# Late modulation as multiply-and-sum on VectorE in the first projection and the down product, instead of TensorE products in the scan

## The diff under test

Each late value is one dot product of silu(c) with one column of `ada_w`. The weights are laid out transposed: 128 partitions hold 128 columns, and 1024 numbers along the free axis are the rows. One `tensor_tensor_reduce` of VectorE multiplies such a row by silu(c), which now lies along the free axis of every partition, sums it, and starts from `ada_b`: 128 late values at once.

- TensorE makes the row of silu(c) for all partitions with eight products against the identity, ahead of everything else, and ScalarE copies it out of banks 0 and 1 (`cond_rows`).
- 24 of the 32 multiply-and-sums (g1, sh2, sc2) are in the first projection: SP loads twelve pairs of 1 MB into two halves of ring slot 0, after blocks 6 and 7 and ahead of block 8, which takes that slot when all 24 are done. A pair's load waits until the pair two places earlier is used up. VectorE takes them between the convolutions and keys, in the order of the diff.
- The other 8 (g2) are between the last convolution tap of the feed-forward and the residual additions behind the down product; SP loads their 4 MB after block 13, when the output product has ended.
- The pieces, turns and copies go from the scan, with their waits and DMAs. The roots of the key sums move to r and the first half of `four`, since `late_ada` was their place; ScalarE's first copy into r therefore waits for the last reciprocal of the keys.

```diff
+LATE_PAIRS = 12
+COND_TURNED = 1
@@ sync
             for b in range(W_OUT):
...
+                if b == W_OUT - 1:
+                    for n in range(LATE_PAIRS):
+                        if n < 2:
+                            sp.wait_ge(S("mod_rows"), N_ADA)
+                        else:
+                            sp.wait_ge(S("late_made"), 2 * (n - 1))
+                        sp.dma_start(late_ada[n % 2].rearrange("p n k -> p (n k)"), dram["late_ada"][n])\
+                            .then_inc(S("late_ada%d" % (n % 2)), 16)
+                    sp.wait_ge(S("late_made"), 2 * LATE_PAIRS)
                 load_block(sp, b)
...
-            for n in range(2 * STEPS):
-                sp.wait_ge(S("mod_rows"), N_ADA + n)
-                for lane in range(KD // 2):
-                    sp.dma_start(late_ada[:, lane, :], dram["late_ada"][n, :, lane * 2 * PIECE:(lane + 1) * 2 * PIECE])\
-                        .then_inc(S("late_ada_in"), 16)
...
+                if b == W_UP + 2:
+                    sp.wait_ge(S("wout"), KD)
+                    for n in range(4):
+                        sp.dma_start(last_ada[:, 2 * n:2 * n + 2, :].rearrange("p n k -> p (n k)"),
+                                     dram["late_ada"][LATE_PAIRS + n]).then_inc(S("late_ada0"), 16)
@@ tensor
+            pe.wait_ge(S("cond_act"), 1)
+            for kc in range(KD):
+                last = mm(bank(kc // 4)[:, kc % 4 * P:(kc % 4 + 1) * P], cond_act[:, kc, 0:1].to_broadcast([P, P]), ident,
+                          start=True, stop=True)
+            last.then_inc(S("mod_turned"), 1)
             pe.wait_ge(*prepared("squares_added", KD - 1))
...
-                if i >= 2:
-                    turn_late(i - 2)
...
-                if i < STEPS:
-                    late_piece(i - 1, 0)
                 second_factor(i - 1)
...
-                if i - 1 < READ_FROM or i == STEPS:
-                    late_piece(i - 1, 1)
...
-                if READ_FROM < i < STEPS:
-                    late_piece(i - 1, 1)
...
-            pe.wait_ge(S("mod_kept"), STEPS)
+            pe.wait_ge(*scalar_single("var_root"))
             pe.wait_ge(S("y_sum"), 3)
@@ scalar
+                if name == "norm1":
+                    act.wait_ge(S("mod_turned"), COND_TURNED)
+                    for b0 in range(2):
+                        A(cond_rows[:, b0 * 512:(b0 + 1) * 512], bank(b0), ACT.Copy).then_inc(S("cond_act"), 1)
...
+                    if name == "r" and i == 0:
+                        act.wait_ge(S("kk_recip"), NJ)
...
-                if i >= 2:
-                    keep_mod(i - 2)
...
-                if i - 1 < READ_FROM or i == STEPS:
-                    keep_late(i - 1)
...
@@ vector
-            for j in range(NJ):
-                scaled_key(j)
+            def late_mod(n, src):
+                V_.tensor_tensor_reduce(src, src, cond_rows, 1.0, prm("ada_b", 16 + n), ALU.mult, ALU.add,
+                                        mod[:, 16 + n, 0:1]).then_inc(S("late_made"), 1)
+            def late_mods(first, pairs):
+                for m in range(first, first + pairs):
+                    dve.wait_ge(S("late_ada%d" % (m % 2)), 16 * (m // 2 + 1))
+                    for i in range(2):
+                        late_mod(2 * m + i, late_ada[m % 2][:, i, :])
+            dve.wait_ge(S("cond_act"), 3)
+            late_mods(0, 1)
+            scaled_key(0)
+            late_mods(1, 2)
+            scaled_key(1)
+            late_mods(3, 2)
+            scaled_key(2)
+            late_mods(5, 2)
+            scaled_key(3)
             decay_sums(0)
             unit_key(0)
             unit_key(1)
             conv(4)
+            late_mods(7, 1)
             decay_sums(1)
             conv(5)
+            late_mods(8, 1)
             unit_key(2)
             unit_key(3)
             conv(6)
+            late_mods(9, 1)
             conv(7)
+            late_mods(10, 2)
...
-            dve.wait_ge(S("mod_kept"), STEPS)
-            tt(mod[:, 16:48, :], mod[:, 16:48, :], per_channel(prm("ada_b", 16, 32), 32, 2), ALU.add)\
-                .then_inc(S("prepared"), 1)
...
+            dve.wait_ge(S("late_ada0"), 16 * (LATE_PAIRS // 2 + 4))
+            for c in range(KD):
+                late_mod(2 * LATE_PAIRS + c, last_ada[:, c, :])
+            dve.wait_ge(S("late_made"), 2 * LATE_PAIRS + KD)
             dve.wait_ge(S("block2_in"), 16)
```

More of the change, by code:

```diff
@@ L299, in two_blocks @@
         gate_w = m1.take(RW)
-        late_ada = m1.take(KD // 2, 2 * PIECE)
+        cond_rows = m1.take(D)
+        m1.take(D)
         at_h = Places(mem, arena, total)
@@ L314, in two_blocks @@
         kk_sq = [tokens[:, 2 * i:2 * i + 2, 0:TC] for i in range(2)]
-        kk_root = late_ada.rearrange("p k c -> p (k c)").rearrange("p (j t) -> p j t", j=NJ)
+        kk_root = [x.rearrange("p a t -> p (a t)")[:, i * TB:(i + 1) * TB] for x in (r, four) for i in range(2)]
+        late_ada = [ring[0][:, i * 2 * D:(i + 1) * 2 * D].rearrange("p (n k) -> p n k", n=2) for i in range(2)]
         ms = Places(mem, ring_at, ring_at + RING * WBLK)
@@ L375, in two_blocks @@
         up_shift = mf.take(RAW_UP)
+        last_ada = Places(mem, arena + 15552, arena + 15552 + 8 * D).take(KD, D)
         m2 = Places(mem, arena, total)
@@ L504, in routed @@
             return S("routed_by_tensor"), ROUTED[name] + i
[L506 removed]
+        PREPARED = {"squares_added": 0, "early_mod": KD - 1, "early_coefs": KD}
         def prepared(name, n):
@@ L687, in place_values @@
                             .then_inc(S("values_placed%d" % (s % 2)), 16)
-            for n in range(2 * STEPS):
-                sp.wait_ge(S("mod_rows"), N_ADA + n)
-                for lane in range(KD // 2):
-                    sp.dma_start(late_ada[:, lane, :], dram["late_ada"][n, :, lane * 2 * PIECE:(lane + 1) * 2 * PIECE])\
-                        .then_inc(S("late_ada_in"), 16)
[L694 to L698, removed]
+            for s in range(STEPS):
+                place_values(s)
             def load_expert(n, half):
@@ L890, in token_spectrum @@
                     last.then_inc(S("mixed"), 1)
[L892 to L911, removed]
             def waits(s, *names):
@@ L1587, in _ @@
                 if n >= 2:
-                    act.wait_ge(S("mod_turned"), n - 1)
+                    act.wait_ge(S("mod_turned"), COND_TURNED + n - 1)
                 A(mod_rows[:, n % 2, :], bank(4 + n % 2), ACT.Copy).then_inc(S("mod_rows_kept"), 1)
@@ L2091, in unit_key @@
                     dve.wait_ge(S("kk_unit"), j)
-                V_.reciprocal(rstd, kk_root[:, j, :]).then_inc(S("kk_recip"), 1)
+                V_.reciprocal(rstd, kk_root[j]).then_inc(S("kk_recip"), 1)
                 dve.wait_ge(S("kk_recip"), j + 1)
@@ L2268, in _ @@
                 .then_inc(S("y_sum"), 1)
-            dve.wait_ge(S("mod_kept"), STEPS)
-            tt(mod[:, 16:48, :], mod[:, 16:48, :], per_channel(prm("ada_b", 16, 32), 32, 2), ALU.add)\
-                .then_inc(S("prepared"), 1)
-            dve.wait_ge(*prepared("late_coefs", 1))
-            stt(out=coef2, in0=mod[:, 32:40, 0], scalar=1.0, in1=prm("norm2_g", 0, KD), op0=ALU.add,
-                op1=ALU.mult).then_inc(S("prepared"), 1)
+            dve.wait_ge(S("late_made"), 2 * LATE_PAIRS)
+            stt(out=coef2, in0=mod[:, 32:40, 0], scalar=1.0, in1=prm("norm2_g", 0, KD), op0=ALU.add, op1=ALU.mult)
             dve.wait_ge(*scalar_single("var_root"))
@@ L2739, in laid_out @@
         "weights": np.stack(blocks),
-        "late_ada": np.ascontiguousarray(i["ada_w"][0][:, early:].reshape(2, KD // 2, P, -1, 2 * PIECE)
-                                         .transpose(3, 0, 2, 1, 4).reshape(-1, P, KD * PIECE)),
+        "late_ada": np.ascontiguousarray(i["ada_w"][0][:, early:].T.reshape(-1, 2, P, D).transpose(0, 2, 1, 3)
+                                         .reshape(-1, P, 2 * D)),
         "experts": np.stack(experts),
```

19 lines of the change are left out of this document (2 added, 17 removed).

## The computation

```
mod_x = silu(c) @ ada_w + ada_b                 # 1024 x 6144
sh1, sc1, g1, sh2, sc2, g2 = split(mod_x, 6)
h = modulate(rms_norm(x, norm1_g), sh1, sc1)    # early: shift and scale before the mixer
y = token_mixer(h, hc, ...)                     # projection, RWKV scan of 8 heads x 2 directions
x = x + g1 * y                                  # late, from here on
h = modulate(rms_norm(x, norm2_g), sh2, sc2)
x = x + g2 * conv_ffn(h, ...)                   # up product, 3x3 convolution, down product
```

## The kernel as it stood

| | us |
|---|---|
| three runs | 1255.06, 1257.06, 1258.49 |
| median | 1257.06 |
| span of the profiled execution | 1251.0 |

### Its profile

One profiled execution on the slowest core, in us unless ns is written; L12 is line 12 of the kernel. 1 busy time (PEld: TensorE's weight loads), 2 busy tenths in 40 slices (PEclk: granted clock), 3 DMA queues, 4 the chain that ended last, 5 costly groups with the idle time before them and its releaser, 6 DMA issues.

```text
span 1251.0 us, 23978 instructions
## 1 busy us (share of the span) xinstructions
PE 1180.8 (94%) x10419; PEld 826.5 (66%) x10419; DVE 540.4 (43%) x1090; ACT 346.5 (28%) x806; POOL 126.3 (10%) x175
## 2 busy tenths in 40 slices
PE   4999988898899999999999999999999979999996
PEld 1435867677778888888888887667687643433333
DVE  4148354455555999981142722563162130111113
ACT  3336154355423222111011211444520132111102
POOL 0003454343101001120000000000000000000000
PEclk9999999999989999999999999999999979999999
DMA  9701023322373343334343333111355459999991
GB/s 392 318 35 35 5 73 103 108 80 79 111 305 135 144 181 147 135 120 184 136 165 135 135 135 135 68 68 68 113 197 201 168 199 409 422 421 420 421 422 72
DMA packets 34952, 225.08 MB, mean 180 GB/s; under 512 B 4192, under 2 KB 7392, under 8 KB 16288
## 3 DMA queue, kind: packets, MB, share of 16 engines
q1 hardware_dynamic: 34448, 222.17, 45.7%
q0 software_dynamic: 256, 1.06, 0.3%
q10 hardware_dynamic: 144, 0.31, 0.1%
HBM read 220.39 MB, written 1.05 MB: 177 GB/s over the span
## 4 chain that ended last, share of the span: by engine, by line
PE 89%; DVE 3%; ACT 3%; issue 2%; DMA 1%; POOL 1%; SPq 0%; DVEq 0%; ACTq 0%
PE ps L774 36%; PE ps L1496 9%; PE ps L1263 6%; PE ps L1342 5%; PE ps L922 5%; PE ps L1547 4%; PE ps L1508 2%; PE ps L1394 2%; PE ps L924 2%; PE ps L806 1%; PE ps L901 1%; PE ps L1473 1%; PE ps L1039 1%; PE ps L1279 1%; PE ps L1379 1%
## 5 line engine op out<-in xcount | busy, mean ns | idle before, releaser
L774 PE MATMUL ps<-mem 128*128 128x256 f32 (+2 forms) x1952 | 475.7, 401 | 1.6 <-DVE mem L2489 1.0
L774 PEld LDWEIGHTS ps<-mem 128*128 128x128 f32 x1952 | 366.1, 190 | 102.6 <-issue 35.7
L2349 DVE SCALAR_TENSOR_TENSOR mem<-ps,mem 128x189 f32<-128x189 f32 (+2 forms) x352 | 148.2, 431 | 12.2 <-ACT mem L1841 1.4
L922 PE MATMUL ps<-mem 64*64 64x64 f32 (+1 forms) x2176 | 102.7, 237 | 10.6 <-issue 2.8
L1496 PE MATMUL ps<-mem 128*34 128x512 f32 x512 | 112.6, 593 | 0.0
L922 PEld LDWEIGHTS ps<-mem 64*64 64x64 f32 x2176 | 86.8, 137 | 34.5 <-issue 14.8
L924 PE MATMUL ps<-mem 64*64 64x64 f32 (+1 forms) x2176 | 100.7, 238 | 3.5 <-issue 3.4
L1608 ACT ACTIVATE mem<-ps 128x512 f32<-128x512 f32 (+4 forms) x110 | 67.8, 639 | 103.4 <-PE ps L924 80.5
L924 PEld LDWEIGHTS ps<-mem 64*64 64x64 f32 x2176 | 86.4, 137 | 4.6 <-issue 4.6
L1496 PEld LDWEIGHTS ps<-mem 128*34 128x34 f32 x512 | 29.7, 112 | 77.0 <-issue 76.8
L2577 DVE TENSOR_TENSOR mem<-ps,mem 128x512 f32<-128x512 f32 x32 | 22.2, 693 | 133.0 <-PE ps L1508 133.0
(11 more groups left out here) (312 smaller groups left out, 1282.2 us busy)
## 6 DMA issues: line engine op xcount, KB each, us to landing
mem<-experts SPq DMA_DIRECT2D x96, 1024.0 KB, 15.5
mem<-weights SPq DMA_DIRECT2D x44, 2048.0 KB, 8.0
mem<-late_ada SPq DMA_DIRECT2D x64, 256.0 KB, 3.6
mem<-weights SPq DMA_DIRECT2D x3, 1536.0 KB, 6.5
mem<-tokens SPq DMA_DIRECT2D x1, 2048.0 KB, 7.9
mem<-mem SPq DMA_DIRECT2D x32, 64.0 KB, 2.9
mem<-consts SPq DMA_DIRECT2D x1, 1519.0 KB, 17.6
mem<-consts POOLq DMA_DIRECT2D x1, 777.0 KB, 4.9
```

What stands on the lines that cost most here:

```text
L774: last = mm(bank(j % banks)[:, 0:nn], w[:, kc, c * P:(c + 1) * P], rr(kc), start=kc == 0, stop=kc == KD - 1)
L922: mm(out[hp, 0, j], lhs[hp, 0, j], rhs[hp, 0, j], start=True, stop=True)
L2349: n(stt(out=o, in0=src[:, r0 + dy:r1 + dy, c0 + dx:c1 + dx], scalar=prm("ffn_conv", tap * 2 * NG + j), in1=o, op0=ALU.mult, op1=ALU.add))
```

## Measured

Faster: a run takes 1.0% less time than it did.

| | before | after |
|---|---|---|
| median of the timed runs, us | 1256.53 (4 runs, 1255.06 to 1258.49) | 1243.40 (4 runs, 1242.84 to 1244.31) |
| ratio, 95% interval | | 0.9896 [0.9877, 0.9914] |
| span of the profiled execution | 1251.0 | 1242.0 |
| first removals start (end of the projection) | 135.33 | 148.47 |
| output product starts | 365.30 | 356.36 |

The change made the kernel faster by 13.1 us; the forecast was 4.5 (1252.5). The two profiled executions differ by 9.0: the first removals come 13.1 us later (forecast 12), the stretch from there to the output product is 22.1 us shorter (forecast 16.5), and behind it everything keeps its distance. The other 4.1 us lie in the choice of the profiled execution, and the first experiment shows that.

What follows compares the result with a forecast made beforehand. The prediction took TensorE to bound most of the span, with VectorE already late in the projection. Projection +12 and scan -16.5 gave -4.5 us from 1257.06: 1252.5 us, its own range 1247 to 1257, range with rivals 1241 to 1264.

Steps and rivals of the forecast that it cites:

- The projection: First projection: 24 added multiply-and-sums on VectorE delay the first removals from 135.3 to near 147.5 us, +12.
- Before 48 us and the down product: Start: eight TensorE products and two ScalarE copies cost nothing; down product: eight multiply-and-sums, 9.2 us, hidden in VectorE's idle time.
- late loads: Scan: two TensorE idles before L901 ended by a DMA, 3.5 us in all; 0.8 and 1.9 come back.
- turns, with the one in the tail: Scan: removing turns gives 0.3 in each of steps 2 to 4, nothing from step 5, 0.95 in the tail.
- pieces and copies of their rows: Scan: first pieces of steps 1 to 7 give 7.0 us, second pieces 1.75 and 2.1, plus the tail's pieces.
- issue stalls that come due: Scan: denser TensorE work meets more waits for nothing the profile shows; 1.5 us taken off the gain.
- everything comes back: Rival listed first: TensorE's 30.8 us in the scan less 3 of issue stalls, against +8; 1237 us, chance 0.18.
- VectorE's queue: Rival: projection pairs 8 to 11 against GpSimd's products push first removals to 151, +16; 1262 us, chance 0.22.
- A draw: Rival: same mechanism as the forecast, with 14 us lost and 14 gained; 1257 us, chance 0.10.
- the clock rival: Three more low-clock stretches in the scan cost up to 10 of the 16.5, +12 kept; 1259 us, chance 0.06.

Runs made afterwards that it cites:

- the first experiment: The kernel before run again without any edit, for its spans and clocks: median 1255.84 us (12 runs), ratio 1.0002.
- the convolutions first: The changed kernel with pair 9 behind the last value convolution instead of ahead of it: 1245.16 us, ratio 0.9919 to the kernel before.
- the scan alone: The changed kernel without its 24 multiply-and-sums and their loads in the projection, those late values being only ada_b: 1231.66 us, ratio 0.9813 to the kernel before.
- loading once: The kernel before with late weights loaded for the first piece alone, all 16 pieces and the turns reading that load: 1242.83 us, ratio 0.9902.
- loading once and no turns: The kernel before with late weights loaded only for the first piece, and the eight turns and the copies behind them left out: 1236.5 us, ratio 0.985.
- the loads kept but unread: The kernel before, pieces reading only the first half of the first load, the other 15 loads going where no product reads: 1247.85 us, ratio 0.9925.
- the kernel without turns: The kernel before without the eight turns and ScalarE's copies behind them; pieces, loads and row copies stay: 1255.93 us, ratio 1.0009.

## Afterwards

### Why the direction was right and the size too small

**The base.** The forecast took the profiled execution as one of the median. It was 4 us shorter. Only runs timed with their span show that 1.8 us lie around it; 1251.0 + 1.8 is below the lowest of the three times that were known. Of the 9.1 us between forecast and measured time, about 4 are this and 5.6 the scan; the projection takes 1.1 back, and what is left is within the spread of the runs.

**The projection**, +12 forecast and +13.1 measured, went by its steps:

| step | forecast | trace |
|---|---|---|
| first multiply-and-sum, first convolution | 64.0, 66.3 | 64.12, 66.54 |
| fourth scaled key done | 90.4 | 90.5 |
| unit keys done, convolutions done | 124.5, 131.8 | 124.6, 132.0 |
| pairs done | 139.8 | 140.5 |
| block 8 out, landed | 139.8, 147.7 | 140.6, 149.1 |
| first removals | 147.5 | 148.47 |

The pitch alone is 1.21 instead of 1.15; beside GpSimd 2.2 as taken. On the chain of the values the missing us is TensorE's clock: granted 0.61 on the mean while it idled and 0.63 while it turned the values (the lower level, 1.2 GHz, from 122.8 to 136.5 us), and the turning took 5.96 instead of 3.95; the forecast allowed 1.0 for that, it was 2.0. The clock alone did not decide it, for the staged keys came as late (148.2): with the convolutions first the values were 3.8 us sooner, and the first removals stayed at 148.61. The scan alone, with no such gap, ends the projection at 134.85. The Trainium skill, "TensorE: Matmul & The Clock Gate", section "HAM oscillation — how this bites in real kernels", says that gaps of TensorE put it back to the lower clock; this gap of 11.60 us agrees. In the scan, where the prediction weighed the rule against the change, the granted clock was 1.00 in the first profile without the pieces. The profiles of the other kernels without them, and the second of the changed kernel, have between 3 and 14 us at half clock, the kernel before 13.6 and 13.5: on the whole no more than before.

**Before 48 us and the down product** cost nothing, as forecast: TensorE's row of conditions runs from 9.48 to 13.27, ahead of sums that come at 15.84 with or without it, and of VectorE's idle time behind the last tap 9.26 us are left, where 6 were expected.

**The scan** is the step that was mis-sized: 16.5 forecast, 22.1 in the profiles, 23.8 by the median of the scan alone. Term by term, each measured as the difference of the medians of neighbouring kernels, in the order before, loading once, loading once and no turns, the scan alone. By the intervals each is known to 3 or 4 us; the scans in the profiles give 8.9, 8.0 and 6.2. In another order the terms differ: the turns are worth nothing while the loads are in.

| term of the sum | forecast | measured |
|---|---|---|
| late loads (DMA idles, one of them in the tail) | 2.7 | 12.7, of it 9.7 with the loads kept but unread |
| turns, with the one in the tail | about 2 | 6.3 |
| pieces and copies of their rows | about 13 | 4.8 |
| issue stalls that come due | -1.5 | within these |

The loads are the error, well beyond the intervals. The prediction read their price from the idle time in front of L901 (3.5 us, and half of one of the two idles). The chain of waits had another number in the row that was quoted: `DMA mem<-late_ada` 4.2% of 230.4 us, 9.7 us. It holds the whole flight of a load when a piece waited for it, and with one buffer a load starts only when the piece before is through. It equals the measured 9.7 perhaps by chance. But it was nearer than the idle time in the kernel without turns too (22.8 and 7.6, measured 19.4), and it said that this chain of load and piece was one of the scan's limits, and the prediction left that row out.

For the turns, the step-by-step reading of the masks (0.3 each in steps 2 to 4, nothing from 5) was too low once the loads no longer limit, and seemed right as long as they do (0 in the kernel without turns). The pieces were priced as if TensorE's time in front of a ready product came back whole; a third came back, or half by the profiles. What came due in its place the waits say in part. VectorE's masks came due with the turns: TensorE waits 6.8 us for VectorE in loading once, 11.5 without the turns. When the pieces go, it waits 2.9 us more on issue, 1.4 on ScalarE and 0.9 on VectorE, and that profile has 10.2 us at half clock instead of 3.3; how much of this is the pieces' and how much differs from profile to profile anyway stays open. That error and the other two have opposite signs, and it is luck that the sum was off by 6 or 7 us only.

**The rivals.** That everything comes back needed 27.8 from the scan: it gave 22 to 24. VectorE's queue would have decided with convolutions later than 135; they ended at 132.0, though its mechanism is there, 2.2 us a product beside GpSimd. The clock in the scan was no lower on the whole than before (above). A draw is 10 to 13 us off. Of the limits under which the prediction called itself wrong (first removals before 142 or after 151, more than one cycle a column, a scan shorter by less than 10 or more than 24) none was passed; the product alone took 1.28 us, where the sum at one cycle a column gave 1.22 and two would give about 2.3 by the same sum. Three of the prediction's own figures don't follow from its terms: halfway to the first rival is 1244.7 and not the 1241 where its range begins, and the time lies beyond it; the least that it gives for the scan, 7.0 and 5.5 less 1.5, is 11 and not 9; the clock rival, 10 of the 16.5 lost and 12 kept, is 1262.6 and not 1259.

### What to carry to other kernels

Don't price a transfer through a single buffer by the idle time before its reader alone: look at the chain's DMA share too, which was the nearer of the two in both kernels here, and test it by loading once. As long as the transfer limits, taking work off the engine beside it can give nothing, as with the turns. Where several chains meet at one point, as values, keys and block 8 at 148.5 us here, moving one of them is worth nothing, and only what all of them pass through (VectorE) is worth moving. Set the profiled execution against the timed runs before taking its span as the base.

### What was unexpected of the hardware

VectorE's multiply-and-sum and GpSimd's product slow each other alike. Groups of VectorE's line in the changed kernel from 60 to 110 us, and then from 126 to 141 (busy us, mean ns of one | idle before):

```profile
L2163 DVE CUSTOM_DVE_ANT_0 mem<-mem 128x1024 f32<-128x1024 f32 x16 | 19.9, 1281 | 21.4 <-DMA mem<-late_ada 21.4
L2163 DVE CUSTOM_DVE_ANT_0 mem<-mem 128x1024 f32<-128x1024 f32 x6 | 13.2, 2244 | 0.0
```

A product of 1024 columns on VectorE goes from 1281 to 2244 ns, and one of 512 columns on GpSimd from 1.26 to 2.25 us (137.24 above), as if each waited for one instruction of the other. And runs of one kernel spread over up to 10 us (the kernel before: 1249.52 to 1259.69 in 23 runs), and the mean clock goes with part of that: the eleven at 0.988 have a mean of 1253.9 us, the seven at 0.983 or 0.984 one of 1257.0. What moves the rest stays open.
